# First norm and split of x by quarters of the features, with fewer constant loads

**Profile.** How to read it: one execution, slowest core, us unless ns; L and a number is a source line. 1 busy time by engine, 2 the same in 40 slices (tenths; PEclk the granted TensorE clock), 3 DMA queues, 4 the chain that set the end, 5 groups by cost and what they waited for, 6 DMA issues and landing times.

```text
span 1685.3 us, 22795 instructions
## 1 busy us (share of the span) xinstructions
PE 1545.0 (92%) x9466; PEld 919.3 (55%) x9466; DVE 693.5 (41%) x842; ACT 391.9 (23%) x422; POOL 197.3 (12%) x129
## 2 busy tenths in 40 slices
PE   5999899898999999979999998988988988989886
PEld 4977679888989998863333422422323323224221
DVE  6768988899997465430121011101201110111111
ACT  4446455563224534320010000000100100100000
POOL 0466550002763000000000000000000000000000
PEclk9999999999999999979999999999999999999998
DMA  8593337434675665769999999999999999999996
GB/s 297 193 223 104 123 126 181 138 108 151 188 185 169 211 219 195 272 247 402 427 426 427 427 427 428 427 428 428 427 428 427 427 428 427 428 427 428 427 427 267
DMA packets 157327, 528.49 MB, mean 314 GB/s; under 512 B 43952, under 2 KB 54576, under 8 KB 107456
## 3 DMA queue, kind: packets, MB, share of 16 engines
q1 hardware_dynamic: 157248, 527.37, 80.5%
HBM read 522.09 MB, written 5.18 MB: 313 GB/s over the span
## 4 chain that ended last, share of the span: by engine, by line
PE 63%; DMA 25%; DVE 7%; ACT 3%; issue 1%; SPq 1%; DVEq 0%; ACTq 0%
DMA buf<-in_w 25%; PE acc L828 14%; PE acc L548 10%; PE acc L550 9%; PE acc L549 9%; PE acc L822 8%; PE mis L782 3%; PE acc L798 3%; DVE wlo L1127 2%; PE mis L689 1%; ACT whi L892 1%; PE mis L636 1%; SPq L500 1%; PE acc L782 1%; ACT sc L965 1%
## 5 line engine op out<-in xcount | busy, mean ns | idle before, releaser
L828 PE MATMUL acc<-buf,gT 128*64 128x512 f32 x2048 | 475.4, 600 | 41.7 <-DMA buf<-in_w 40.6
L828 PEld LDWEIGHTS acc<-buf,gT 128*64 128x64 f32 x2048 | 132.8, 136 | 369.1 <-issue 240.7
L1127 DVE TENSOR_TENSOR wlo<-raw,whi 128x2048 fp32r<-128x2048 f32 x100 | 240.1, 2401 | 129.6 <-ACT whi L892 127.8
L892 ACT ACTIVATE whi<-raw 128x2048 fp32r<-128x2048 f32 x100 | 192.0, 1920 | 312.8 <-PE acc L550 308.0
L822 PE MATMUL acc<-buf,hT 128*64 128x512 f32 x1024 | 235.1, 602 | 25.6 <-DMA buf<-in_w 15.8
L548 PE MATMUL acc<-xh,whi 128*128 128x256 f32 x640 | 186.0, 291 | 11.2 <-DVE wlo L1127 11.2
L549 PE MATMUL acc<-xl,whi 128*128 128x256 f32 x640 | 183.3, 286 | 0.0
L550 PE MATMUL acc<-xh,wlo 128*128 128x256 f32 x640 | 183.1, 286 | 0.0
L822 PEld LDWEIGHTS acc<-buf,hT 128*64 128x64 f32 x1024 | 70.3, 137 | 169.6 <-issue 126.0
L1466 DVE TENSOR_TENSOR hid<-sgm,acc 128x512 f32<-128x512 f32 x16 | 11.0, 688 | 340.2 <-PE acc L828 340.2
L1445 DVE TENSOR_TENSOR xo<-acc,xo 128x1024 f32<-128x1024 f32 x64 | 78.4, 1225 | 149.9 <-PE acc L798 149.9
(11 more groups left out here) (273 smaller groups left out, 1874.2 us busy)
## 6 DMA issues: line engine op xcount, KB each, us to landing
buf<-in_w SPq DMA_DIRECT2D x384, 1024.0 KB, 26.3
raw<-in_w_in SPq DMA_DIRECT2D x64, 1024.0 KB, 5.3
raw<-in_w_out SPq DMA_DIRECT2D x16, 1024.0 KB, 5.0
raw<-in_w_attn_up SPq DMA_DIRECT2D x8, 1024.0 KB, 5.6
raw<-in_w_ssm_up SPq DMA_DIRECT2D x8, 1024.0 KB, 5.1
Tm<-lag_scratch SPq DMA_DIRECT2D x64, 64.0 KB, 4.3
raw<-in_w_glu SPq DMA_DIRECT2D x4, 1024.0 KB, 5.2
x<-in_x SPq DMA_DIRECT2D x2, 1024.0 KB, 6.7
```

The source lines that it names most:

```text
L828: ins = mm(acc[64 * h:64 * h + 64, int(w == "w3")], gT[:, 2 * k + i, SLOTS * e2:SLOTS * e2 + SLOTS], b[:, 1024 * i + 512 * h:1024 * i + 51 ...
L892: a(whi[:, n % SPL], raw[:, n % RAW], ACT.Copy).then_inc(hi_ready, 1)
L1127: tt_(wlo[:, n % SPL], raw[:, n % RAW], whi[:, n % SPL].bitcast(F32), ALU.subtract).then_inc(lo_ready, 1)
```

**Timings so far.**

| what | before |
|---|---|
| time, median of 3 runs | 1686.45 us (1685.53 to 1686.97) |
| the profiled execution: its own time | 1687.11 us |
| the profiled execution: its span | 1685.3 us |
| TensorE (PE) busy | 1545.0 us, 92% |
| VectorE (DVE) busy | 693.5 us, 41% |
| ScalarE (ACT) busy | 391.9 us, 23% |
| bytes moved by DMA | 528.49 MB, mean 314 GB/s |
| chain that ended last | PE 63%, DMA 25%, DVE 7%, ACT 3% |

**Computes.**

```python
def rmsnorm(x, g):
    xf = x.astype(jnp.float32)
    y = xf * lax.rsqrt(jnp.mean(xf * xf, axis=-1, keepdims=True) + RMS_EPS)
    return (y * g.astype(jnp.float32)).astype(x.dtype)
...
    for l in range(DEPTH):
        xn = rmsnorm(x, norm1[l])
        x = x + hybrid_mixer(xn, l, slopes, w_in[l], q_gain[l], k_gain[l], lam_q1[l],
...
    h = xn @ w_in
```

**Change tried.** Of x: the product with the norm's weights is taken out of the norm. Each quarter of 512 features is scaled by the tokens' reciprocal root mean square alone (quarters 0 and 1 on ScalarE, 2 and 3 on VectorE), turned by eight transposes into half of the PSUM tensor `mis`, and multiplied by the norm's weight, now one number for each partition, as it is read out of PSUM into `xh` and `xl`. Quarters 0 and 1 are turned before unit 0, quarter 2 after unit 0 and quarter 3 after unit 1. The reciprocal root is taken once for both halves of the tokens. Units 0 to 3 each wait for their own quarter. Of the loads: the norm's weights come as 128 x 16 in place of a broadcast to 128 x 2048, both halves of x are issued first, the parameters come from arrays laid out on the host in five loads behind the third unit, and `dist` and `dsk` come behind the load of unit 5.

The diff, without the declarations of tiles and semaphores and without the host's layout code:

```diff
@@ -401,9 +402,8 @@
         def _(sp):
             for tt in range(TT):
                 sp.dma_start(x0[:, tt], io["x"][tt * P:(tt + 1) * P]).then_inc(x_in[tt], 16)
-                if tt == 0:
-                    sp.dma_start(ident[:], io["ident"]).then_inc(c_load, 16)
-                    sp.dma_start(n1b[:], io["norm1"].broadcast_to([P, D])).then_inc(n1_in, 16)
+            sp.dma_start(ident[:], io["ident"]).then_inc(c_load, 16)
+            sp.dma_start(n1f[:], io["norm1_features"]).then_inc(c_load, 16)
             for n, (b, ku) in enumerate(UNITS):
                 w, col = BLOCKS[b][:2]
                 if n >= RAW:
@@ -413,23 +413,17 @@
                              ).then_inc(landed[n % RAW], 16)
                 if n == 2:
 
-                    sp.dma_start(st[:, 0], io["lam_re"]).then_inc(s_load, 16)
-                    sp.dma_start(st[:, 1], io["lam_im"]).then_inc(s_load, 16)
-                    for g2 in range(2):
-                        sp.dma_start(st[64 * g2:64 * g2 + 64, 2], io["log_dt"][g2:g2 + 1, :].broadcast_to([64, GRP])
-                                     ).then_inc(s_load, 16)
-                    for ri in range(2):
-                        sp.dma_start(b_in[:, ri], io["b"][ri]).then_inc(s_load, 16)
-                        sp.dma_start(c_in[:, ri], io["c"][ri]).then_inc(s_load, 16)
-                    sp.dma_start(dist[:], io["dist"]).then_inc(s_load, 16)
-                    for s in range(STEPS):
-                        sp.dma_start(dsk[GP * s:GP * s + GP], io["d_skip"]).then_inc(s_load, 16)
-                    for h2 in range(2):
-                        sp.dma_start(sm[64 * h2:64 * h2 + 64, 0:1], io["q_gain"]).then_inc(s_load, 16)
-                        sp.dma_start(sm[64 * h2:64 * h2 + 64, 1:2], io["k_gain"]).then_inc(s_load, 16)
-                    sp.dma_start(sm[:, 2:3], io["head_gain"]).then_inc(s_load, 16)
-                    for i, v in enumerate(("lam_q1", "lam_k1", "lam_q2", "lam_k2")):
-                        sp.dma_start(lamv[:, i], io[v].broadcast_to([P, DK])).then_inc(s_load, 16)
+                    sp.dma_start(st[:, 0:3].rearrange("p k g -> p (k g)"), io["s5_rows"]).then_inc(s_load, 16)
+                    sp.dma_start(b_in[:].rearrange("p r g n -> p r (g n)"), io["b"].rearrange("r p n -> p r n")
+                                 ).then_inc(s_load, 16)
+                    sp.dma_start(c_in[:].rearrange("p r g n -> p r (g n)"), io["c"].rearrange("r p n -> p r n")
+                                 ).then_inc(s_load, 16)
+                    sp.dma_start(sm[:, 0:3], io["gains"]).then_inc(s_load, 16)
+                    sp.dma_start(lamv[:].rearrange("p k e -> p (k e)"), io["lams"].broadcast_to([P, 4 * DK])
+                                 ).then_inc(s_load, 16)
+                if n == 5:
+                    sp.dma_start(dist[:], io["dist"]).then_inc(late_load, 16)
+                    sp.dma_start(dsk[:], io["d_skip"]).then_inc(late_load, 16)
                 if n in (10, 13):
                     b = int(n == 13)
                     evacuated(sp, b)
@@ -537,7 +531,7 @@
                              view(xo, tt * D + c * 512, cols)).then_inc(stored, 16)
             sp.wait_ge(stored, 16 * 4)
 
-        N_SLOAD = 4 + 4 + 1 + STEPS + 4 + 1 + 4
+        N_SLOAD = 5
 
         @block.tensor
         def _(pe):
@@ -571,14 +565,20 @@
                     ins.then_inc(logits, 1)
 
 
-            pe.wait_ge(c_load, 16)
-            for tt in range(TT):
-                pe.wait_ge(x_scaled, tt + 1)
-                bank = mis if tt == 0 else acc
-                for k in range(KT):
-                    ins = nc.tensor.transpose(view(bank, k * P, [[1, P]]), x0[:, tt, k * P:(k + 1) * P], ident[:])
+            def turn_x(q):
+                pe.wait_ge([xs_act, xs_dve][q // 2], TT * (q % 2 + 1))
+                if q >= 2:
+                    pe.wait_ge(x_ready, q - 1)
+                for kk in range(4):
+                    for tt in range(TT):
+                        c = (4 * q + kk) * P
+                        ins = nc.tensor.transpose(view(mis, 1024 * (q % 2) + kk * S + tt * P, [[1, P]]), x0[:, tt, c:c + P],
+                                                  ident[:])
                 ins.then_inc(x_turned, 1)
-            pe.wait_ge(x_ready, TT)
+
+            pe.wait_ge(c_load, 32)
+            turn_x(0)
+            turn_x(1)
 
             halves = {"GLU": (gh, gl), "AT": (oh, ol), "SS": (sh, sl), "OUT": (mh, ml)}
             for n, (b, ku) in enumerate(UNITS):
@@ -594,6 +594,8 @@
                     pe.wait_ge(s_ready, ku + 1)
                 if kind == "OUT":
                     pe.wait_ge(m_ready, ku + 1)
+                if n < 4:
+                    pe.wait_ge(x_ready, n + 1)
                 pe.wait_ge(lo_ready, n + 1)
                 r = n % SPL
                 for i in range(4):
@@ -609,7 +611,8 @@
                             w = [t[:, r, 512 * i:512 * i + 512] for t in (whi, wlo)]
                             ins = three(acc[:, 2 * (b % 2) + m], a[0], a[1], w[0], w[1], first, last)
                 ins.then_inc(unit_used, 1)
-
+                if n < 2:
+                    turn_x(n + 2)
 
                 if A0 <= n <= A0 + NA + 1 and n > A0:
                     pe.wait_ge(rows_out, n - A0)
@@ -879,10 +882,20 @@
                 act.wait_ge(x_in[tt], 16)
                 a(xjunk[:, tt], x0[:, tt], ACT.Square, accum_out=rstd[:, tt:tt + 1]).then_inc(rms_sum, 1)
                 own(rms_sum)
-            for tt in range(TT):
-                act.wait_ge(x_turned, tt + 1)
-                a(view(xh, tt * P, [[S, KT], [1, P]]), view(mis if tt == 0 else acc, 0, [[P, KT], [1, P]]), ACT.Copy
-                  ).then_inc(x_hi, 1)
+            def scale_x(q):
+                act.wait_ge(rstd_ready, 1)
+                for tt in range(TT):
+                    xq = x0[:, tt, 512 * q:512 * q + 512]
+                    a(xq, xq, ACT.Copy, scale=rstd[:, tt:tt + 1]).then_inc(xs_act, 1)
+
+            def x_to_hi(q):
+                act.wait_ge(x_turned, q + 1)
+                if q == 0:
+                    act.wait_ge(c_load, 32)
+                for kk in range(4):
+                    ins = a(xh[:, 4 * q + kk], view(mis, 1024 * (q % 2) + S * kk, [[1, S]]), ACT.Copy,
+                            scale=n1f[:, 4 * q + kk:4 * q + kk + 1])
+                ins.then_inc(x_hi, 1)
                 own(x_hi)
 
             def hi(n):
@@ -893,8 +906,15 @@
                 own(hi_ready)
 
             for n in range(NU + 4):
+                if n in (3, 4):
+                    x_to_hi(n - 1)
                 if n < NU:
                     hi(n)
+                if n == 0:
+                    scale_x(0)
+                    scale_x(1)
+                if n < 2:
+                    x_to_hi(n)
                 if n == PREP:
 
                     act.wait_ge(s_load, 16 * N_SLOAD)
@@ -1109,17 +1129,24 @@
                     link(stt(t, t, -0.5, x, ALU.mult, ALU.mult))
                     link(stt(y if step < 2 else x, t, 1.5, y, ALU.add, ALU.mult))
 
-            for tt in range(TT):
-                dve.wait_ge(rms_sum, tt + 1)
-                rsqrt_mean(rstd[:, tt:tt + 1], D)
-                if tt == 0:
-                    dve.wait_ge(n1_in, 16)
-                stt(x0[:, tt], x0[:, tt], rstd[:, tt:tt + 1], n1b[:], ALU.mult, ALU.mult).then_inc(x_scaled, 1)
-                own(x_scaled)
-            for tt in range(TT):
-                dve.wait_ge(x_hi, tt + 1)
-                tt_(view(xl, tt * P, [[S, KT], [1, P]]), view(mis if tt == 0 else acc, 0, [[P, KT], [1, P]]),
-                    view(xh, tt * P, [[S, KT], [1, P]]).bitcast(F32), ALU.subtract).then_inc(x_ready, 1)
+            dve.wait_ge(rms_sum, TT)
+            rsqrt_mean(rstd, D)
+            v.tensor_copy(sm[:, 36:37], sm[:, 4:5]).then_inc(rstd_ready, 1)
+            own(rstd_ready)
+
+            def scale_x(q):
+                for tt in range(TT):
+                    xq = x0[:, tt, 512 * q:512 * q + 512]
+                    ts(xq, xq, rstd[:, tt:tt + 1], None, ALU.mult).then_inc(xs_dve, 1)
+
+            def x_to_lo(q):
+                dve.wait_ge(x_hi, q + 1)
+                if q == 0:
+                    dve.wait_ge(c_load, 32)
+                for kk in range(4):
+                    ins = stt(xl[:, 4 * q + kk], view(mis, 1024 * (q % 2) + S * kk, [[1, S]]), n1f[:, 4 * q + kk:4 * q + kk + 1],
+                              xh[:, 4 * q + kk].bitcast(F32), ALU.mult, ALU.subtract)
+                ins.then_inc(x_ready, 1)
                 own(x_ready)
 
             def lo(n):
@@ -1204,8 +1231,16 @@
                 return tt_(x, x, stats.unsqueeze(len(stats.shape)).broadcast_to(list(x.shape)), ALU.mult)
 
             for n in range(NU + 4):
+                if n == 1:
+                    scale_x(3)
+                if n in (3, 4):
+                    x_to_lo(n - 1)
                 if n < NU:
                     lo(n)
+                if n == 0:
```

(20 more changed lines are left out.)

**Forecast.** A serial chain bounds the first 28 us, then TensorE sets the time. 8.8 us earlier, less 3.6 given back, plus 1.4 regained, is 6.6, less 0.4 for waits: 1680.2 us, range 1677.5 to 1683.5.

**Effect.** The kernel needs nearly the same time, 0.35% less.

The changed kernel takes 1679.77 us (median of 8 runs, 1678.64 to 1681.65), the kernel before beside it 1685.93 us (8 runs). The medians differ by 6.2 us. The ratio is 0.9965, with a 95% interval of 0.9956 to 0.9974, which is 5.9 us less, between 4.4 and 7.4. The profiled execution took 1679.18 us with a span of 1677.4; its span is 7.9 us shorter than that of before, more than the medians differ.

What follows compares the result with a forecast made beforehand.

Steps and rivals of the forecast that it cites:

- TensorE sets the time from the first product on: From the first projection matmul at 27.8 us until 97.4 us TensorE bounds the chain, so an earlier start passes on.
- The 1 MB broadcast ahead of the second half of x: Norm-weight load before the projections; removing it saves 2.5 us at 424 GB/s, so x is in at 8.4 us.
- The new start: First projection matmul at 18.9 to 19 us after root, scaling, eight transposes, copies and subtractions; 8.8 us earlier.
- 16 transposes between units: Quarters 2 and 3 of x turned between units 0, 1 and 2; gives back 3.6 us.
- Full clock for unit 0: Around the old start the granted clock was 0.50 after 7 us idle; staying full regains some 1.4 us.
- The many small loads: Constant loads feed parameter preparation, off the chain; fewer of them give nothing more.
- The expert weights: Their loads start behind mixer events and shift with them; no separate size given.
- The way to the other side: Finer quarters make VectorE late for units 1 to 3; TensorE waits twice, about 4 us; time 1688; no separate chance.
- 0.4 for waits of TensorE: Allowance taken off the net gain of 6.6 us for waits.

**Why the prediction was right.**

The forecast was 1680.2 us with a range of 1677.5 to 1683.5; 1679.77 was measured, against 1685.93 before.

The main cause of the gain is that unit 0, the first megabyte of weights that TensorE multiplies, no longer waits for the whole of x to be turned and split, but for the quarter of the features that it reads; the first product starts at 19.87 us in place of 27.82. It was shown by putting that wait back into a variant of the changed kernel that turns all quarters before unit 0: with each unit waiting for its own quarter that variant took 1680.62 us, with unit 0 waiting for all four 1685.09, 0.9999 of the kernel before (0.9990 to 1.0008), its first product at 27.25 us. So in that variant this one wait is worth 4.5 us, beside 6.2 us between the medians before and after. While it stood, nothing measurable was left of the other parts together: the broadcast taken away, the engines overlapping by quarters, and the low part of the first weight unit made ahead of that of x (before, it was the last step that unit 0 waited for, 2.30 us). With the finer wait in place the broadcast is worth 2.56 us of the start; the earlier low part was not tested by itself.

- **TensorE sets the time from the first product on, so an earlier start passes on.** Right. The start moved by 7.95 us, the end of TensorE's unbroken stretch of products by 7.55 (97.40 to 89.85), and the whole span of the two traced executions by 7.9.
- **The 1 MB broadcast ahead of the second half of x costs 2.5 us.** The size is right: with the broadcast put back the first product came 2.56 us later, and the kernel took 1681.63 us, 1.9 more. The path was another. The forecast let the start hang on the second half of x, its squares and the root; in the trace the root was ready at 12.5 us and ScalarE at 13.08, when it had copied the first weight unit, and it is this unit's load that the broadcast held up (its copy began at 13.72 us with the broadcast, 11.16 without).
- **The new start, estimated at 18.9 to 19 us.** It was 19.87. The scaling waited for ScalarE to copy the first weight unit (to 13.08 us) and took 0.7 us for each half and not 0.6, eight transposes took 1.95 us and not 1.8, four copies out of PSUM 1.57 and not 1.5, and four subtractions 1.66 and not 1.4, with hand-overs of some tenths between. The gain at the start was 0.9 us smaller than forecast.
- **16 transposes between units give back 3.6 us.** This is the term that was mis-sized: they gave back 2 x 0.87 = 1.74 us on the chain. The 3.65 us that it was sized from are sixteen transposes at 0.23 us each, while TensorE still ran at half its rate; between units, at the full rate, eight took 0.87. The forecast had the full clock for unit 0 and priced the transposes beside it at the half rate. The two errors, a start 0.9 us too early and 1.9 us too much given back, partly cancelled.
- **Full clock for unit 0 gives about 1.4 us.** Right in size, where it comes. The kernel before, with 44 unused transposes to keep TensorE from idling, had its stretch shortened from 69.58 to 68.20 us, 1.38 us, and in the changed kernel's profile unit 0 was at full rate from its second product on. But "it should stay full" was wrong for the changed kernel as it ran: the transposes ahead of unit 0 still went at half rate (0.23 us each), so there was no full rate to keep, and TensorE came to it just in time for the second product. Elsewhere it came later: unit 0 was slow for 3.8 us with the many loads put back, 5.9 with the broadcast put back and 2.7 with all quarters turned first, so an execution of the changed design can lose 1.2 to 2.6 us there. That the medians differ by 6.2 us while the two profiled executions differ by 7.9 fits this, but the share of such executions was not measured.
- **The many small loads are off the chain.** Right: in the kernel before, fewer loads alone gave a ratio of 1.0009 (0.9999 to 1.0018), and the many put back into the changed kernel cost 0.6 us, within the scatter.
- **The expert weights shift with the mixer.** Right. From the routing (a VectorE instruction at 737.36 us before, 729.64 after) to the end it took 947.9 us before and 947.8 after.
- **The way to the other side, VectorE late for units 1 to 3.** It did not come: VectorE was 4.9 us of 5 busy between 20 and 25 us, but TensorE waited for nothing from the first product to the end of its stretch.

The sum from the traces: 7.95 earlier, 1.74 given back and 1.38 regained make 7.59 us, beside 7.55 at the end of the stretch. The forecast's own sum was 6.6 there, less 0.4 for waits of TensorE that did not come, so it was 1.4 us short of the traced executions. That it met the medians' 6.2 to a few tenths is in part luck: the errors of its terms cancelled in part, and the medians moved less than the traced executions did.

**What to carry to other kernels.**

Before a long stretch in which one engine sets the time, ask which data its first instruction reads, and let it wait for that alone; the rest of the preparation can hide behind the stretch. Smaller pieces without this finer wait gave nothing here, even with the broadcast gone (1685.09 us against 1685.85 for the kernel before beside it). Size an instruction that is moved by its duration at the place where it will stand: the same transposes took 0.23 us each ahead of the stretch and 0.11 inside it.

**What the runs showed of the hardware that was not expected.**

The granted clock of a stretch in these rows can't be trusted ahead of its first change. In the changed kernel with the broadcast put back, the rows from 20 to 36 us say 1.00 throughout, while products came 0.21 us apart until 28.36 us and 0.12 after; 0.21 is the pace that belongs to a granted 0.50 (1.2 GHz) in the kernel before, and 0.12 to 1.00 (2.4 GHz). Read the spacing of equal instructions beside the clock.

When TensorE comes to its full rate differs between executions of nearly the same program: 0.2, 3.8 and 5.9 us after the start of unit 0 in three kernels that differ ahead of it only in loads and by 2.6 us of start. In the old order the second sixteen transposes took 1.97 us in one execution, 3.50 and 3.67 in two others, and the programs were the same or nearly so up to there. The Trainium skill, in "TensorE: Matmul & The Clock Gate", Part 1, also says that the number of slow matmuls at the start of one kernel varies from run to run. The traces fit this, though none of the kernels was traced twice.

Transposes alone brought TensorE to the full rate: in the kernel before with TensorE kept busy, sixteen float32 transposes took 3.65 us, and the next sixteen, with nothing else on TensorE between, 1.97. The Trainium skill, in "TensorE: Matmul & The Clock Gate", Part 4, says that the full-rate state does not engage for transposes; these 1.97 us differ, and decide here.
